# First FFN's start, its turn to the output product, and the step before the mixer: loads, sums and tiles in another order

**Profile.** One profiled execution on the slowest core, in us unless ns is written; L12 is line 12 of the kernel. 1 busy time (PEld: TensorE's weight loads), 2 busy tenths in 40 slices (PEclk: granted clock), 3 DMA queues, 4 the chain that ended last, 5 costly groups with the idle time before them and its releaser, 6 DMA issues.

```text
span 1317.8 us, 16779 instructions; the slowest of 8 cores (1299.5 to 1317.8 us)
## 1 busy us (share of the span) xinstructions
PE 1210.4 (92%) x6418; PEld 1021.6 (78%) x6418; DVE 870.3 (66%) x1270; ACT 567.1 (43%) x896; POOL 56.6 (4%) x37
## 2 busy tenths in 40 slices
PE   5959999999999999999975989999998888988896
PEld 3448888888888888888875978888887877866675
DVE  1696666756666666666452697876665557888676
ACT  4643333333333333333232553343554445667574
POOL 0000000000000000000000021220140000000000
PEclk9979999999999999999987999999999898998899
DMA  8805334423443466445296132444425523469994
GB/s 257 262 1 147 108 112 120 153 84 120 125 140 109 144 169 183 133 152 167 76 320 185 55 98 72 141 131 122 120 88 162 176 80 97 144 200 322 287 319 149
DMA packets 129810, 198.57 MB, mean 151 GB/s; under 512 B 8486, under 2 KB 64932, under 8 KB 129476
## 3 DMA queue, kind: packets, MB, share of 16 engines
q1 hardware_dynamic: 129460, 196.90, 48.7%
q0 software_dynamic: 272, 0.61, 0.1%
HBM read 172.82 MB, written 24.66 MB: 150 GB/s over the span
## 4 chain that ended last, share of the span: by engine, by line
PE 73%; DVE 11%; DMA 9%; ACT 3%; issue 3%; SPq 1%; POOL 0%; DVEq 0%; ACTq 0%; POOLq 0%
PE ps L735 22%; PE ps L737 22%; PE ps L736 22%; DVE wlo L1887 3%; DMA strip<-in_w_ffn_out_dram 3%; DMA strip<-in_w_ffn_in_dram 2%; PE ps L731 2%; DMA g_raw<-gc_scr 1%; PE ps L799 1%; DVE wL L1626 1%; PE ps L743 1%; ACT whi L1364 1%; PE ps L1049 1%; DVE gL L1837 1%; DVE opL L1648 1%
## 5 line engine op out<-in xcount | busy, mean ns | idle before, releaser
L735 PE MATMUL ps<-opH,wH 128*128 128x512 f32 x616 | 246.8, 401 | 8.3 <-issue 7.0
L736 PE MATMUL ps<-opL,wH 128*128 128x512 f32 x616 | 244.8, 397 | 0.0
L737 PE MATMUL ps<-opH,wL 128*128 128x512 f32 x616 | 244.7, 397 | 0.0
L1887 DVE TENSOR_TENSOR wlo<-strip,whi 128x1024 fp32r<-128x1024 f32 x118 | 143.4, 1239 | 38.8 <-ACT whi L1364 37.4
L1364 ACT ACTIVATE whi<-strip 128x1024 fp32r<-128x1024 f32 x118 | 123.8, 1058 | 58.1 <-PE ps L737 20.1
L735 PEld LDWEIGHTS ps<-opH,wH 128*128 128x128 f32 x616 | 116.8, 190 | 33.8 <-issue 7.2
L737 PEld LDWEIGHTS ps<-opH,wL 128*128 128x128 f32 x616 | 116.8, 190 | 28.1
L1230 ACT ACTIVATE wH<-wr 128x512 fp32r<-128x512 f32 x121 | 75.5, 631 | 143.4 <-PE ps L737 124.1
L736 PEld LDWEIGHTS ps<-opL,wH 128*128 128x128 f32 x616 | 117.0, 190 | 24.4
L1626 DVE TENSOR_TENSOR wL<-wr,wH 128x512 fp32r<-128x512 f32 x121 | 85.2, 710 | 67.8 <-ACT wH L1230 66.7
L735 PE MATMUL ps<-wH,gH 128*128 128x512 f32 x308 | 121.2, 394 | 3.8 <-DVE wL L1626 3.8
(11 more groups left out here) (319 smaller groups left out, 2330.0 us busy)
## 6 DMA issues: line engine op xcount, KB each, us to landing
late_w<-in_w_ada_dram SPq DMA_DIRECT2D x112, 256.0 KB, 5.1
strip<-in_w_ffn_in_dram SPq DMA_DIRECT2D x44, 512.0 KB, 14.3
g_raw<-g_scr SPq DMA_DIRECT2D x35, 512.0 KB, 3.7
strip<-in_w_in_dram SPq DMA_DIRECT2D x32, 512.0 KB, 4.9
ra<-in_w_ffn_in_dram SPq DMA_DIRECT2D x22, 512.0 KB, 6.3
ru<-in_w_ffn_in_dram SPq DMA_DIRECT2D x22, 512.0 KB, 7.9
g_scr<-gs SPq DMA_DIRECT2D x44, 256.0 KB, 6.7
wr<-in_w_ffn_out_dram SPq DMA_DIRECT2D x22, 512.0 KB, 13.6
```

The lines of the kernel that those rows point to most:

```text
L735: pe.matmul(out, lh, rh, start=start, stop=False, skip_group_check=shared)
L736: pe.matmul(out, lh, rl, start=False, stop=False, skip_group_check=shared)
L737: return pe.matmul(out, ll, rh, start=False, stop=stop, skip_group_check=shared)
L1887: dve.tensor_tensor(slo[split_of(p)[0]][:, :], strip[raw_of(p)[0]][:, :], shi[split_of(p)[0]][:, :].bitcast(F32), ALU.subtract).then_inc(s ...
```

**Starting point.**

- time, median of 2: 1321.58 us
- the profiled execution: its time, its span: 1320.37 us, 1317.8 us (core 5)
- PE busy: 1210.4 us, 92%
- DVE, ACT busy: 870.3 us, 567.1 us

**Reference program.**

```python
def adaln_norm(x, g, mod, base):
    h = rms_norm(x, g)                       # x * rsqrt(mean(x^2) + eps) * g
    return h * (1.0 + mod_vec(mod, base + 1)) + mod_vec(mod, base)
def macaron_ffn(x, mod, base, g, w_in, w_out):
    h = adaln_norm(x, g, mod, base)
    return x + 0.5 * mod_vec(mod, base + 2) * swiglu(h, w_in, w_out)
# x (1024, 1024), ctx (256, 1024); w_ada (1024, 9*1024); w_in (1024, 2*2816); w_out (2816, 1024)
mod_lat = (silu(c) @ w_ada + b_ada).reshape(b, 9, D)      # mod_ctx the same from c_ctx
x   = macaron_ffn(x,   mod_lat, 0, g_ffn1, w_ffn1_in, w_ffn1_out)
ctx = macaron_ffn(ctx, mod_ctx, 0, g_ffn1, w_ffn1_in, w_ffn1_out)
h_lat = adaln_norm(x, g_mix, mod_lat, 3);  h_ctx = adaln_norm(ctx, g_mix, mod_ctx, 3)
...  # windowed attention and a 2-D DFT over (positions, channels), gated and merged, then a second FFN
```

**Modification.**

- Start: the eight loads of the modulation row with the scale come first, then four tiles of the second half of the tokens, the weights of column 0, the other tiles, then the second row. A token tile is scaled in place by VectorE and turned by a plain transpose; ScalarE and VectorE do tiles by pairs (`tile_pair`), with operands A11, A12 and a difference between the pairs. TensorE does the scale row first, then the tiles, then product A11, and only then the context's tiles and the second row. S1 and S4 are each split in one instruction of 2048 columns instead of four of 512. Column 1's weights are loaded after operand S3.
- Turn to the output product: units 2 to 5 of the result are loaded between the weights, not after them; two weight blocks more are split while the last column runs; unit 2 onward no longer waits for saved sums, only for made ones. Eleven weight differences move from the first token product to the context product.
- Before the mixer: other order of the norms, splits and spectrum products, two more strips are loaded early, and the low part of the context (`Cl`) moves from GpSimd to VectorE.

```diff
@@ -58,7 +58,7 @@
-T_AT = {3: 0, 1: 5, 5: 18, 4: 30}
+T_AT = {3: -11, 1: 3, 5: 18, 4: 30}
@@ -115,15 +115,23 @@
+def raw_slots():
+
+    early = [0, 1, 0, 1, 2, 3, 4] + [(p - 2) % RAWS for p in range(7, ST_DEEP)]
+    turn = [RAWS + s for s in range(DEEP)] + early[-RAWS:]
...
+    return out
+TILE = (4, 5, 6, 7, 0, 1, 2, 3, 8, 9)
+OP_NTH = (0, 2, 1, 3, 4, 5, 6)
@@ -211,17 +222,18 @@
-        x_in = at("x_in", 0, [P, NKT, D])
+        x_in = at("x_in", 0, [P, NB, D])
+        x_ctx_in = at("x_ctx_in", RNG + 16384, [P, 2, D])
-        d_f = at("d_f", piece(7), [P, 4, NT])
+        d_f = at("d_f", RAW + 8192, [P, 4, NT])
-        sq_out = at("sq_out", piece(9), [P, D])
+        sq_out = at("sq_out", RNG + 12288, [P, D])
@@ -469,16 +481,20 @@
-            return min(end, E2 + (2 if s == 7 else 0)) if f == NF - 1 else end
+            return min(end, E2 + max(0, s - 4)) if f == NF - 1 else end
+        def ada_of(m, k):
+            return ada[k] if m else ada[2 + k % 6]
@@ -516,24 +536,25 @@
-            for t in range(0, NKT, 2):
-                tile_load(t)
-                tile_load(t + 1)
-                if t < NB:
-                    ada_load(1, t)
-                    ada_load(1, t + 1)
+                sp.dma_start(ada_of(m, k)[:, :], T["w_ada"][k * P:(k + 1) * P, m * D:(m + 1) * D]).then_inc(wide_in[k], 16)
+            for k in range(KD):
+                ada_load(1, k)
+            for n in range(4):
+                tile_load(n)
             raw_load(0)
+            for n in range(4, NKT):
+                tile_load(n)
             for k in range(KD):
-                sp.wait_ge(ada_used, k + 1)
+                sp.wait_ge(ada_used, KD + max(0, k - 5))
                 ada_load(0, k)
             sp.wait_ge(x_even, NKT)
             sp.wait_ge(x_odd, NKT)
             sp.dma_start(xc_scr, xc_turn[:, :, :].rearrange("p k n -> p (k n)")).then_inc(xc_out, 16)
-            raw_load(1)
+            sp.wait_ge(op_lo, 4 * S3 + 4)
+            raw_load(1)
             def g_save(f):
-            sp.wait_ge(used, BLOCKS * (NF - 1) + 4)
-            for n in range(4):
+            sp.wait_ge(used, BLOCKS * (NF - 1) + 3)
+            for n in range(2):
                 w_load(n)
             sp.wait_ge(lo_set, BLOCKS * (NF - 1))
             sp.wait_ge(g_saved[0], 32 * STEPS)
             g_load(0)
-            for n in range(4, STEPS):
+            for n in range(2, 5):
+                w_load(n)
+            sp.wait_ge(used, BLOCKS * (NF - 1) + 4)
+            for n in range(5, 8):
                 w_load(n)
             g_load(1)
+            for n in range(8, STEPS):
+                w_load(n)
             sp.wait_ge(used, BLOCKS * (NF - 1) + 7)
-            for n in range(STEPS, STEPS + 4):
-                w_load(n)
+            w_load(STEPS)
+            w_load(STEPS + 1)
             g_save(NF - 1)
+            g_load(2)
+            w_load(STEPS + 2)
+            w_load(STEPS + 3)
             for n in range(1, 4):
                 sum_save(STEPS - 1, n)
-            for n in range(STEPS + 4, 2 * STEPS):
+            g_load(3)
...
             sp.wait_ge(used, E2)
             sp.wait_ge(xc_out, 16)
             sp.dma_start(x_ctx[:, :, :].rearrange("p k n -> p (k n)"), xc_scr).then_inc(xc_out, 16)
+            sp.wait_ge(g_saved[1], 48 * STEPS)
+            g_load(5)
             sp.wait_ge(vec_saved, 16)
             sp.wait_ge(lo_set, E2)
-            for v in range(2, UNITS):
-                q, w = divmod(v - G_CTX, G_PER) if v >= G_CTX else (-1, 0)
+            for v in range(G_CTX, UNITS):
+                q, w = divmod(v - G_CTX, G_PER)
@@ -671,9 +705,9 @@
-                if p == 2:
+                if p == 4:
                     sp.wait_ge(used, END2)
-                if p == 4:
@@ -725,10 +759,10 @@
-                        if plain:
-                            mm = pe.transpose(out, x_in[:, t, kk * P:(kk + 1) * P], ident[:, :])
+                        if plain or n < NB:
+                            mm = pe.transpose(out, tile_in(t)[:, kk * P:(kk + 1) * P], ident[:, :])
                         else:
-                            mm = pe.matmul(out, x_in[:, t, kk * P:(kk + 1) * P], dg[:, t, :], start=(k == 0), stop=True, skip_group_check=True)
+                            mm = pe.matmul(out, tile_in(t)[:, kk * P:(kk + 1) * P], dg[:, t, :], start=(k == 0), stop=True, skip_group_check=True)
@@ -753,30 +787,18 @@
-            for t in range(0, NB, 2):
-                turn_in(t)
-                turn_in(t + 1)
-                ada_mm(1, t)
-                ada_mm(1, t + 1)
+            for k in range(KD):
+                ada_mm(1, k)
             ada_turn(1)
-            for n in range(NB, NKT + 2):
+            for n in range(NB):
                 turn_in(n)
-            pe.wait_ge(mod_set, 1)
-            for k in range(KD):
-                ada_mm(0, k)
-            ada_turn(0)
-
...
-                        pe.wait_ge(op_lo, 4 * o + k + 1)
+                        pe.wait_ge(op_lo, 4 * OP_NTH[o] + k + 1)
                 if f == 0:
+                    for n in range(NB, NKT + 2):
+                        turn_in(n)
+                    for bank in (1, 4):
+                        pe.wait_ge(x_even, NKT + 1)
+                        pe.matmul(ps[:, bank, :], wH[0][:, 0:P], wH[0][:, :], start=True, stop=True)
+                    for k in range(KD):
+                        ada_mm(0, k)
+                    ada_turn(0)
                     pe.wait_ge(ctx_lo, KD + 1)
@@ -965,14 +995,13 @@
             for k in range(KD):
                 if k == 0:
                     pe.wait_ge(z_mul, 6)
+                if 2 <= k < 6:
+                    tile_dft(k + 2)
                 if k % 2 == 0:
-                    if k > 0:
-                        tile_dft(3 + k // 2)
-            tile_dft(NB - 1)
@@ -1237,41 +1260,56 @@
+            def tile_pair(n):
+
+                for z in (n, n + 1):
+                    tile_stat(z)
+                if n < NB:
+                    for z in (n, n + 1):
+                        turned_even(z)
+
             row_copy(1)
+            tile_pair(0)
+            tile_pair(2)
+            act.wait_ge(gain_set, 1)
+            act.wait_ge(x_even, 4)
+            for k in range(4):
+                op_high(A11, k, xf[0][0][:, k, :], gained(k))
+            tile_pair(4)
+            blocks_to(1)
+            act.wait_ge(x_odd, 4)
+            for k in range(4):
+                op_high(A12, k, xf[1][0][:, k, :], gained(4 + k))
+            tile_pair(6)
+            act.wait_ge(x_odd, NB)
+            for k in range(4):
+                act.activation(s1_f[:, k, :], xf[1][1][:, k, :], ACT.Copy, scale=gained(4 + k)).then_inc(a22_f, 1)
+            tile_pair(NB)
             for n in range(NB, NKT + 2):
                 turned_even(n)
+            act.wait_ge(x_turned, 2 * NKT + 4)
+            blocks_to(2)
...
-            blocks_to(2)
             for k in range(KD):
                 act.activation(ctxH[:, k, 0:CTX], xc_f[:, k, 0:CTX], ACT.Copy, scale=gained(k, 1)).then_inc(ctx_hi, 1)
             for k in range(4):
-                act.wait_ge(sum_f, 2 * k + 2)
+                act.wait_ge(sum_f, 4 + 2 * k + 2)
                 op_high(N2, k, n2_f[:, k, :])
             blocks_to(4)
-            for k in range(4):
-                op_high(A12, k, xf[1][0][:, k, :], gained(4 + k))
             row_copy(0)
             act.wait_ge(mod_set, 2)
             act.activation(ctxH[:, :, CTX:BITS], modT[:, 0, :, :], ACT.Copy).then_inc(ctx_hi, 1)
             for k in range(4):
-                act.wait_ge(sum_f, 8 + k + 1)
+                act.wait_ge(sum_f, 4)
                 op_high(S3, k, d_f[:, k, :], gained(k))
-            for k in range(4):
-                op_high(S1, k, s1_f[:, k, :])
+            act.activation(opH[S1][:, :, :], s1_f[:, :, :], ACT.Copy).then_inc(op_hi, 4)
             blocks_to(6)
             act.wait_ge(sum_f, 12)
                 op_high(A22, k, xf[1][1][:, k, :], gained(4 + k))
-            for k in range(4):
-                op_high(S4, k, xf[1][0][:, k, :])
+            act.wait_ge(sum_f, 16)
+            act.activation(opH[S4][:, :, :], xf[1][0][:, :, :], ACT.Copy).then_inc(op_hi, 4)
                 X, Y, Z = bank_of(f)
-                    for s, n in enumerate((STEPS, STEPS, 2 * STEPS)):
-                        act.wait_ge(gs_saved[s], 16 * n)
+                    act.wait_ge(gs_made, 4 * STEPS)
@@ -1428,23 +1466,29 @@
-            act.wait_ge(used, END2)
+            tok_norm(4)
+            tok_high(3)
+            tok_norm(5)
+            tok_high(4)
+            tok_norm(6)
+            hi_to(3)
+            tok_high(5)
+            tok_norm(7)
+            hi_to(5)
+            tok_high(6)
+            hi_to(6)
+            tok_high(7)
+            act.wait_ge(sum_out, 8)
+            act.activation(x_own[:, :], acc[:, 1, :], ACT.Copy)
+            hi_to(7)
             act.wait_ge(c_set, KD + 1)
```

(206 more changed lines are left out.)

8 lines of the change are left out of this document (removed).

**Forecast.** The prediction took the kernel to be bound by TensorE, busy nearly everywhere, so the change could win only where TensorE stands: 1321.6 - 20 - 5 + 2 = 1298.6, said as 1298 us, with a range of 1282 to 1311.

**After the run.** New time over old: 0.9894, so faster.

The changed kernel takes 1307.35 us (median of 11) against 1320.97 us: ratio 0.9894 with a 95% interval of 0.9876 to 0.9913, so 14.0 us less (11.5 to 16.4). That is faster, but within 2%. The profiled execution took 1303.89 us, with a span of 1301.5 us on its slowest core, core 1.

What follows compares the result with a forecast made beforehand.

Steps and rivals of the forecast that it cites:

- Start, forecast +2 us: Start: gain mostly apparent; later second row, operands behind it about 5 us shorter, last wait ending as before; about +2 us.
- the last wait at the start: Start: S4 and the first sum's copy still end this wait near 90 to 94 us, as before.
- the second row starts near 63 us: Start: second modulation row, half of L743 (14 us), now behind all tiles, starts near 63 us; shift at about 80, not 74.
- 25 + 22 + 8.5: Start, ScalarE's list: first row about 25 us, eight tiles by pairs 22 us, A11, A12 and third set of four 8.5 us.
- Turn to the output product, forecast -20 us: Turn: the 14.7 us wait goes, about 2 us more from the clock, and 3.8 us at the token products; about -20 us.
- the 8.2 us stays: Turn to the output product: TensorE's wait of 8.2 us for the first unit stays.
- The third wait of the forecast: Where token products begin: 3.8 us left of 18.5 us, where VectorE also makes weight differences; those move ahead.
- Before the mixer, forecast -5 us: Before the mixer: TensorE waits 7.5 and 2.4 us; about half should go, -5 us.

**Why the prediction was right in its range, and where its terms were wrong.**

The forecast was 1298 us (1282 to 1311), as 20 us less at the turn to the output product, 5 less before the mixer and 2 more at the start. Measured were 1307.35 us, 14.0 us below the kernel before. The direction and the range held; the median was 9 us above the forecast. The largest miss was the start, 10 us too cheap; the two other terms missed by 7 and 8 us in opposite directions and all but cancelled, which was luck.

The main cause of the outcome: the change wins about 26 us in two later places, where TensorE's waits of 14.7 us and of 7.5 and 2.4 us went, and gives about half of it back at the start. With the new start alone the kernel took 1333.51 us, ratio 1.009 (1.0064 to 1.0115), 11.9 us slower; with the start and the step before the mixer new and the turn to the output product old, the ratio was 0.9994 (0.9968 to 1.0021).

**Start, forecast +2 us, measured +11.9 us.** The forecast followed ScalarE's list through the token tiles and the context's tiles to a second modulation row near 63 us, and from there to a last wait that ends near 90 to 94 us. TensorE finished the first row at 24.38 us (forecast 25), and ScalarE then went through the tiles by pairs, each with a wait. The chain of waits of the changed kernel (start, length, what):

```profile
24.38 0.59 ACT mod_row L1230
...
57.80 1.05 ACT sq_out L1219 x2
...
61.05 0.67 DVE s_f L1721
...
66.85 0.61 DVE xc_turn L1647
67.51 5.49 PE ps L765 x24
73.00 0.77 PE ps L841 x2
73.77 13.84 PE ps L777 x32
...
97.35 5.23 issue
102.58 0.77 PE ps L769
```

In the kernel before, on its core 5, the last wait at the start ended at 90.10 us:

```profile
90.10 0.77 PE ps L735
```

The step that failed is "the second row starts near 63 us": it started at 73.77 us. Up to the third set of four (forecast 25 + 22 + 8.5, so 55.5 us) ScalarE's list was costed well: it reached the context's tiles at 57.80 us. From the row on the sum fitted too; the next 28.8 us were forecast as 27 to 31. What failed lies between, where 6 us were given to the context's tiles and 16 us passed. VectorE's list puts eight sums (`s_f`, `n_f`, 61.05 to 66.85 us) ahead of its copies of the context's tiles, and TensorE can't turn the next tile until they are out of PSUM: it waited 5.2 us. Only ScalarE's list had been followed. With those copies put ahead of the sums, the second row started 7.7 us earlier and product N2 5.7 us earlier (97.58 against 103.31 us on core 5).

The wait also cost clock. The stretches of the changed kernel from 20 to 70 us (stretch, length, busy us of PE, PEld, DVE, ACT and POOL with their instructions, granted clock, DMA share, GB/s):

```profile
20.00:40.00 20.00, 11.01 (x51) 5.98 (x48) 9.58 (x20) 12.60 (x23) 0.00 (x0) 0.81 0.95 317
40.00:60.00 20.00, 12.87 (x60) 11.39 (x60) 13.14 (x24) 14.99 (x29) 0.00 (x0) 0.67 0.49 159
60.00:70.00 10.00, 3.62 (x19) 3.46 (x20) 7.69 (x13) 2.07 (x6) 0.00 (x0) 0.66 0.00 0
```

The granted clock is 0.81, 0.67 and 0.66, and TensorE stood 15.3 us in five pieces for the scaling of tiles; the kernel before had 1.00 up to 60 us. These are means over stretches partly at half (1.2 GHz) and partly at full clock (2.4 GHz). After the wait of 5.2 us, 24 matmuls of the context's tiles took 5.49 us, all at half clock (0.50 from 68 to 74 us on core 5); with the copies first, 32 of them took 3.82 us at a granted clock of 1.00. The Trainium skill, "TensorE: Matmul & The Clock Gate", Part 1, says that the array is held at half clock by default and that activity releases it; by that rule the stretches with pauses should be low, and this trace agrees.

VectorE's order is not the whole of it. With the copies first, N2 still started 7.5 us later than in the kernel before (97.58 against 90.10 us on core 5), and 3.6 us later than the upper end of the forecast. Some 2.3 us of that are ScalarE's list up to the context's tiles, and TensorE then waited 2.8 us instead of 0.8 for VectorE's copy of the second row; the rest stays open.

The forecast that the last wait at the start is for the copy of the first sum, behind operand S4, was right: with that copy put behind S3 product N2 started with no wait, at 95.57 us, where the changed kernel waits 8.2 us and starts it at 103.31 us (core 5).

**Turn to the output product, forecast -20 us, measured -13.2 us** (difference of the ratios 0.9894 of the changed kernel and 0.9994 with the old turn; taking the two intervals as independent, 8.9 to 17.5; by TensorE's marks 13.7 us up to the context's sum of squares and 2.5 us in the token products). The forecast was that a wait of 14.7 us is for a unit whose load is issued behind the weights. The chain of waits of the kernel before shows it:

```profile
692.03 17.59 DMA g_raw<-gc_scr
709.64 1.07 ACT gH L1339
710.73 1.23 DVE gL L1837
711.96 0.61 DVE wL L1626
712.70 0.55 PE ps L735
```

That load was issued 19.3 us after the context's first product had begun (672.76 us) and took 17.59 us. In the changed kernel it is issued as that product begins (693.68 and 693.70 us) and takes 6.2 us, and the wait is gone. With the turn taken back it is 14.2 us again, and with the turn alone changed it is gone too. The turn's edits (the order of the loads, two blocks split earlier, no wait for saved sums, weight differences moved) were not tried one by one. That the 8.2 us stays was right (7.6 us). Missed was a new wait: splitting weight blocks of the output product while the last column runs puts them into the in-order lists before their data is there. The chain of waits of the changed kernel:

```profile
665.23 10.02 DMA wr<-in_w_ffn_out_dram
675.27 0.64 ACT wH L1253
...
678.60 0.39 DVE vecs L1814 x4
679.03 0.47 PE ps L884
```

ScalarE and VectorE stood for a weight load of 10.02 us, `vecs` stood behind them, and TensorE waited 4.1 us for it and went on at half clock (12 matmuls at 0.43 us instead of 0.23). From the last late turn to `vecs` takes 5.7 us on the median core of the changed kernel (3.8 to 7.4) and 3.0 us in the kernel before, with the new start alone and with the turn taken back: about 3 us lost. The third wait of the forecast, 3.8 us where the token products begin, went only in part. It stands on every core of the three kernels with the old turn (3.7 or 3.8 us); where the weight differences were moved, a wait of 2.3 us for a copy by ScalarE stands in its place on every core.

**Before the mixer, forecast -5 us, measured -12.7 us** (difference of the ratios 1.009 and 0.9994; 7.8 to 17.5). The forecast let half of two waits of TensorE go. The term was halved without a reason from the rows: both waits, 7.5 and 2.4 us, went, and with them the low clock (granted 0.83 from 1015 to 1035 us in the kernel before, 1.00 from 985 to 1025 us in the changed one). By TensorE's marks the stretch went from 100.6 to 90.5 us; the two kernels with the old step have 100.6 and 100.8 us. Which of the edits there did it (two strips loaded earlier, another order of norms and spectrum products, `Cl` moved from GpSimd to VectorE) was not tried alone and stays open.

So a loss and a gain were forecast too small and another gain too large, and these misses cancelled in part: +11.9 instead of +2, -12.7 instead of -5, -13.2 instead of -20.

**What to carry to other kernels.**

Where several engines work down fixed lists, follow each list through a reordered stretch, not only the busiest one: here ScalarE's list was costed well up to the last tiles, and 5.2 us of waiting came from VectorE copying four tiles out of PSUM eight instructions too late. With a load issued among the weights, ahead of the ones needed later, a wait of 14.7 us went away; the same change showed the reverse, that work put early into an in-order list blocks all behind it until its data lands. When a wait goes, count the slow clock behind it as well: 12 matmuls at 0.43 us instead of 0.23 behind a wait of 4.1 us make some 2.4 us more. And look for a wait in a window wide enough to hold it in both kernels, as a change moves it in time.

**What the runs showed of the hardware.**

A third level of TensorE's clock: with the turn alone changed the granted clock was 0.80 from 100 to 170 us on all eight cores, and with the first sum's copy early 0.80 to 0.81 from 120 to 200 us on all eight, with TensorE busy throughout; in the second a matmul came every 0.26 us instead of 0.23 (core 5). With the old start put back, cores 2 to 5 were granted 0.80 from 100 to 170 us, and cores 0, 1, 6 and 7 1.00 in the same execution. The Trainium skill, "TensorE: Matmul & The Clock Gate", Part 1, names a peak-current limiter that takes a whole die (four cores) to 13/16 of full clock (0.8125) once three of its cores run dense matmuls, and holds it there while the load lasts. The level agrees. That it takes a whole die does not, by the run just named. That it holds as a rule does not either: in the kernel before all eight cores were granted 1.00 from 100 to 660 us, with TensorE busy for 557 to 560 us of these 560.

The parts did not disturb each other up to the mixer: in four kernels (before, with the new start alone, with the old turn put back, changed), each stretch between marks changed only with its own part, and was otherwise the same within 1.0 us (the turn 117.3, 118.3 and 117.6 us with the old order; the step before the mixer 100.6 and 100.8 old, 90.5 and 90.5 new).
